# Low halves of expert 1's gate and up weights written by GpSimd instead of VectorE

**Trace summary.** One profiled execution on the slowest core, in us unless ns is written; L12 is line 12 of the kernel. 1 busy time (PEld: TensorE's weight loads), 2 busy tenths in 40 slices (PEclk: granted clock), 3 DMA queues, 4 the chain that ended last, 5 costly groups with the idle time before them and its releaser, 6 DMA issues. The chain is left out here.

```text
span 897.9 us, 16425 instructions
## 1 busy us (share of the span) xinstructions
PE 785.7 (88%) x6255; PEld 495.7 (55%) x6255; DVE 563.9 (63%) x924; ACT 440.5 (49%) x852; POOL 247.9 (28%) x168
## 2 busy tenths in 40 slices
PE   4999989859899999986899999987199999998884
PEld 3666634335456653423456666634188878776641
DVE  6643559767354452128777877355858777787748
ACT  6432012456763321226567766443236767876723
POOL 3112986730225000002000100000132554434304
PEclk9999989979999999988999999988589999999998
DMA  9415794701013357893111111135569899999764
GB/s 315 104 51 147 250 299 144 241 0 48 0 51 98 83 175 248 258 303 133 47 48 72 71 51 68 49 119 208 170 217 338 298 280 307 303 336 342 219 210 189
DMA packets 98691, 154.70 MB, mean 172 GB/s; under 512 B 13573, under 2 KB 63301, under 8 KB 98610
## 3 DMA queue, kind: packets, MB, share of 16 engines
q1 hardware_dynamic: 91266, 132.97, 44.5%
q0 software_dynamic: 5728, 16.94, 7.5%
q10 hardware_dynamic: 1616, 3.70, 1.1%
HBM read 128.97 MB, written 27.48 MB: 174 GB/s over the span
## 5 line engine op out<-in xcount | busy, mean ns | idle before, releaser
L922 POOL TENSOR_TENSOR kv<-kv,gt 128x1024 f32<-128x1024 f32 x32 | 79.7, 2518 | 51.5 <-DMA kv<-in_cache_k 51.5
L2369 PE MATMUL ps<-hT_reg,w_reg 128*128 128x344 f16 x280 | 86.6, 309 | 0.0
L2371 PE MATMUL ps<-hT_reg,w_reg 128*128 128x344 f16 x280 | 86.5, 309 | 0.0
L2370 PE MATMUL ps<-hT_reg,w_reg 128*128 128x344 f16 x280 | 86.5, 309 | 0.0
L950 POOL TENSOR_TENSOR rst<-rst,neghalf 128x1 f32<-128x1 f32 (+3 forms) x27 | 24.7, 917 | 215.0 <-DVE rst L1883 215.0
L986 POOL DMA_INDIRECT sum_scratch<-kv,dest x23 | 60.6, 2636 | 78.2 <-DMA sum_scratch<-kv,dest 72.4
L2369 PE MATMUL ps<-w_reg,hT_reg 128*128 128x512 f16 x192 | 73.3, 382 | 1.9 <-ACT kv L1164 1.9
L2370 PE MATMUL ps<-w_reg,hT_reg 128*128 128x512 f16 x192 | 73.0, 380 | 0.0
L2371 PE MATMUL ps<-w_reg,hT_reg 128*128 128x512 f16 x192 | 73.0, 380 | 0.0
L1902 DVE TENSOR_REDUCE mxs<-ps 128x1 f32<-128x640 f32 (+7 forms) x48 | 45.7, 952 | 32.7 <-PE ps L2742 32.6
L1329 ACT ACTIVATE hT_reg<-ps,mxn 128x128 f32<-128x128 f32 (+7 forms) x64 | 47.1, 740 | 18.5 <-DVE mxn L1903 17.1
(11 more groups left out here) (437 smaller groups left out, 2071.6 us busy)
## 6 DMA issues: line engine op xcount, KB each, us to landing
kv<-in_cache_k SPq DMA_DIRECT2D x64, 256.0 KB, 3.2
w_reg<-in_w_gate SPq DMA_DIRECT2D x16, 1024.0 KB, 6.9
w_reg<-in_w_up SPq DMA_DIRECT2D x16, 1024.0 KB, 13.4
w_reg<-in_w_down SPq DMA_DIRECT2D x16, 1024.0 KB, 14.3
w_reg<-in_w_in SPq DMA_DIRECT2D x12, 1024.0 KB, 7.1
mix_reg<-in_cache_v SPq DMA_DIRECT2D x32, 256.0 KB, 3.1
kv<-in_cache_v SPq DMA_DIRECT2D x32, 256.0 KB, 3.0
mix_reg<-in_x_prompt SPq DMA_DIRECT2D x8, 512.0 KB, 8.5
```

Source lines behind the costliest of these rows:

```text
L922: pool.tensor_tensor(pg, pg, qbc[:, b % 2].unsqueeze(1).to_broadcast([P, 2, 512]), ALU.mult).then_inc(s_kq, 1)
L2369: pe.matmul(out, lh, rh, start=start, stop=False)
L2370: pe.matmul(out, lh, rl, start=False, stop=False)
L2371: return pe.matmul(out, ll, rh, start=False, stop=stop)
```

**Old kernel.**

- time, median of 3: 895.69 us
- profiled execution: 899.62 us, span 897.9 us
- TensorE busy: 785.7 us (88%)
- VectorE busy: 563.9 us (63%)
- ScalarE busy: 440.5 us (49%)
- GpSimd busy: 247.9 us (28%)
- 668 to 683 us: TensorE busy, DMA share: 14.93 of 15.00 us, 0.99

**Reference program.**

```python
def hier_moe(h, w_rg, b_rg, w_re, b_re, w_gate, w_up, w_down):
    ...
    gates = jnp.sum(jax.nn.one_hot(ids, N_EXPERTS, dtype=jnp.float32) * w2[..., None], axis=1)
    hid = jax.nn.silu(jnp.einsum('td,edf->tef', t, w_gate)) * jnp.einsum('td,edf->tef', t, w_up)
    hid = hid * gates[..., None].astype(hid.dtype)
    out = jnp.einsum('tef,efd->td', hid, w_down)
    return out.reshape(B, L, D)
```

**Patch.** ScalarE, after it has written each high half of expert 1's gate and up, also writes the float32 weight back over itself, times 64. GpSimd then computes each low half as a plain subtraction, after the gathers for experts 0 and 1 and before the wait for the end of the routing and the gathers for experts 2 and 3. VectorE no longer splits these two matrices; before its first weight split in slot 0 it waits until GpSimd's two are done, so that the count in `s_mlo` keeps its meaning.

```diff
+            def split_first(done, s, part):
+                dst, src, hi = expert_parts(s, 1)[part]
+                pool.tensor_tensor(dst, src, hi, ALU.subtract).then_inc(done, 1)
+
...
             gather(0)
             gather(1)
+            for part in range(2):
+                pool.wait_ge(s_mh2, part + 3)
+                split_first(s_mlo, 1, part)
             pool.wait_ge(s_route, 1)
             gather(2)
             gather(3)
...
             split_down(0, 16)
-            split_gate_up(1, 0)
-            split_gate_up(1, 1)
+            act.wait_ge(s_mw[1], 32)
+            for dst, src, _ in expert_parts(1, 0)[0:2]:
+                act.activation(dst, src, ACT.Copy, scale=SC)
+                act.activation(src, src, ACT.Copy, scale=SC).then_inc(s_mh2, 1)
             for e in range(2):
                 read_tokens(e, 0)
                 read_tokens(e, 2)
...
+                if e == 0:
+                    dve.wait_ge(s_mlo, 4)
                 if e + 2 < NE:
                     split_gate_up(e + 2, 0)
                     split_gate_up(e + 2, 1)
...
             read_tokens(1, 1)
             read_tokens(1, 3)
-            split_gate_up(1, 0)
-            split_gate_up(1, 1)
             for e in range(NE):
                 slot(e)
```

**Estimate beforehand.** The prediction took TensorE's 0.80 us wait for expert 1's low halves as all the move could directly remove. With 0.7 us given back, 895.7 less 0.1 and a little for calmer transfers gave 895.3 us, range 892.3 to 898.6.

**Effect.** The edit cost 1.0% of the run time.

| | before | after |
|---|---|---|
| median | 896.56 us (894.09 to 899.62, 6 runs) | 903.27 us (901.70 to 907.13, 6 runs) |
| ratio of the runs, 95% interval | | 1.0103 [1.0077, 1.0130] |
| span of the profiled execution | 897.9 us | 901.4 us |

The medians differ by 6.7 us, and the ratio says 9.2 (0.0103 x 896.56). The ratio takes in all 39 runs of the changed kernel, whose median is 906.08 us, and the table's median only six of them. Both times lie well above the forecast of 895.3 us and outside its range.

The account below looks back on a forecast made before the run.

Parts of the forecast that it names:

- GpSimd is free for the new work: After its fourth gather, 648.02 us, GpSimd was idle; two subtracts of 5.0 us each would end about 658.1, before 666.6.
- the 0.8 us: At expert 1's start, TensorE's 0.80 us wait for VectorE's low halves was all the move could directly take away.
- 0.7 given back: TensorE, starting expert 1 earlier, meets the unchanged chain of ScalarE's copy and VectorE's low half for expert 2: 0.7 us lost.
- calmer transfers: A little taken off the time beyond the net 0.1 us, from 895.7 to 895.3 us in all.
- ScalarE's extra copies: Two in-place copies, each about as long as its 1.81 us copy, would fall into ScalarE's 15.61 us of idle time.
- The way to slower that was named: Expert 2's gather, delayed to about 658.1, lands after about 676 us: about 900 us; slower overall had chance 0.12.

**Why the prediction was wrong.**

**The main cause.** GpSimd's two 128x2048 subtracts were put beside the tail of the routing on VectorE. Beside them, 8.08 us long together, a VectorE subtraction of 128x16 with two operands in SBUF stood still: 8.64 us instead of 0.17. The routing's tail, the copies of expert 0's tokens behind it, and so the first product of expert 0 came later by 7.1 us (19.40 us after the first gather was issued, instead of 12.29); the rest of the hold fell into waits that VectorE had there anyway. The change costs 6.7 us by the medians in one comparison (903.27 against 896.56) and 7.8 us in another (903.99 against 896.19). With the same two subtracts started only after the routing, and the rest of the change kept, the first product came at 11.92 us and the kernel took 0.9980 [0.9947, 1.0013] of the time before.

**The step that failed** is "GpSimd is free for the new work", by which the pair was to run beside the routing at no cost. Its queue was empty, and its work did end in time (654.2 us, forecast 658.1; 4.04 us for each subtract, forecast 5.0). But the step priced the new work only on its own engine, and asked of VectorE only whether it would wait for the result. VectorE was in the middle of the routing's chain at that moment, and that chain decides when the experts can start. The kernel before already showed this in its timeline at 130 us. Here are the two rows, one for each engine:

```profile
129.57 6.72 POOL L922 TENSOR_TENSOR kv<-kv,gt 128x1024 f32<-128x1024 f32 x2 [3.37 <-DMA kv<-in_cache_k]
...
130.15 3.92 DVE L1572 SCALAR_TENSOR_TENSOR w_reg<-w_reg 128x2048 f16<-128x2048 f32 x1 [2.69 <-ACT w_reg L1051]
```

Two multiplies that take 2.35 us each when undisturbed took 6.72 us, and VectorE's split of 128x2048 took 3.92 us instead of the 2.28 us that the same shape takes elsewhere in that trace. The average of 2.52 us for GpSimd's multiply, from which the prediction estimated the subtract, hides this.

The Trainium skill, "SBUF — State Buffer", section "Who interferes with whom", states it as a rule: a VectorE instruction with two SBUF inputs and a GpSimd instruction that reads SBUF exclude each other, and the one that comes second waits for the whole of the first. By that rule the routing's small subtraction waits for a whole 128x2048 operation. The traces agree on the length, with 4.64 us beside one such operation of 4.07 us. They also show the exception that the page makes for VectorE instructions with at most one SBUF input: copies out of PSUM kept their 0.59 us in the midst of GpSimd's work. On who comes second they differ: the record of the held subtraction begins 0.5 us before that of GpSimd's first subtract (645.58 against 646.09), which leaves room for its 0.17 us, and yet it was held.

**Where the 0.8 us went** was forecast rightly: 0.8 us saved at expert 1, 0.7 given back at the chain for expert 2. TensorE no longer waited 0.8 us for expert 1's low halves, and met the chain through ScalarE's and VectorE's work for expert 2 again: from the end of expert 1's gate and up to that of expert 2's it took 15.76 us before (676.15 to 691.91 by ScalarE's first operation of each slot), 16.54 us in the changed kernel (681.50 to 698.04) and 16.56 us with the two subtracts started after the routing (674.01 to 690.57). In the changed kernel TensorE waits there twice for VectorE, 0.39 and 0.55 us. What was gained was given back. The further 0.3 us that the forecast took off for calmer transfers has no row behind it, and no run shows it: with the two subtracts started after the routing, where the loss is absent, the ratio's interval of 0.9947 to 1.0013 is far too wide for that.

**ScalarE's extra copies** cost nothing that shows, as forecast: its 15.61 us of idle time shrank by 3.66 us to 11.95.

**TensorE's clock** added to the delay in one of the two traces of the changed kernel. From the first product to the end of gate and up of expert 0 it took 12.55 us at a granted clock of 0.81, where the kernel before took 11.63 us at 0.88 and the changed kernel on the second chip 11.59 us, also at 0.88. This part goes with the execution and not with the change.

**The way to slower that was named**, the gather of expert 2 landing too late beside the earlier load of expert 3, did not come about. That load did start earlier (336 GB/s between 655 and 668 us, 207 before), but TensorE's only wait for gathered tokens between 600 and 780 us was the 2.7 us for expert 0 that the kernel before has as well. The outcome was slower by another way, through an engine that the prediction had taken as a spectator.

**The exclusion of the other causes** rests on two runs. In the kernel before with three such subtracts merely added, with no earlier load and no extra copies, the small subtraction took 12.65 us and the time was 1.0102 [1.0065, 1.0140] of before. With two added it took 8.63 us and the first product came at the same 19.40 us as in the changed kernel. At the end of gate and up of expert 2 this kernel stood 7.0 us behind the kernel before, the changed kernel 7.1 and 8.1 us in its two traces (the larger one with the lower clock right behind the first product). Its total, 1.0037 [0.9999, 1.0075], lay below that of the changed kernel, on a chip where all but one of 25 runs of the kernel before ranged over 8.0 us. So the hold and the delay up to expert 2 are shown to a few tenths of a microsecond, and their weight in the total only to within a few microseconds: why the two added subtracts cost less in the total than the change is not settled.

**What to carry to other kernels.**

Before work moves to GpSimd, look at what VectorE does in that stretch. If VectorE's operations there take two operands from SBUF and lie on the chain of waits, the move can cost nearly the whole length of the GpSimd operations, however small those of VectorE are: here 7.1 us for 8.08 us of subtracts, through an operation of 0.17 us. A free queue is no free engine. A better place here was where VectorE reads PSUM or has slack: the same two subtracts, started 8.9 us after the first gather issue instead of 5.4 (behind the routing), cost nothing that could be measured. And an average of many executions of a line hides such collisions; compare single rows of the same shape.

**What the runs showed of the hardware.**

- The hold did not end with the GpSimd operation that was running: with two queued back to back the small subtraction took 8.63 us, with three 12.65 us, so VectorE got no turn between them. With GpSimd waiting for a semaphore between the two, VectorE was let in after 4.62 us, did an operation of one operand in 0.17 us, and was then held again for 4.08 us. The Trainium skill, "SBUF — State Buffer", section "Who interferes with whom", has the second wait for a whole instruction; here it was the whole run of queued ones. In all six traces with a held subtraction its record begins 0.5 us before GpSimd's first subtract, while the issue of the fourth gather was still under way. Beside such an issue alone, in the kernel before, it took 0.17 us. When VectorE's request came in the midst of the first subtract (653.20 us, the first having begun at 650.42), it did get its turn between the two. What decides between these cases was not tried.
- GpSimd's issue of a gather slowed as well beside VectorE's splits. In the kernel before, the first issue for expert 3 took 2.95 us while two splits ran from 662.84 us; in the changed kernel, with no split there, it took 1.03 us. The rows, the first of before and the second of the changed kernel:

```profile
663.08 2.95 POOL L974 DMA_INDIRECT hT_reg<-h_scratch,tok  x1 [3.84 <-PE ps L2864]
...
669.15 1.03 POOL L978 DMA_INDIRECT hT_reg<-h_scratch,tok  x1 [4.74 <-PE ps L2873]
```

  The first issue for expert 2 took 2.88 and 2.89 us beside a split in these two kernels, and 1.03 us with the subtracts started after the routing, where no split ran beside it. So the issue of an indirect DMA took about 1.9 us longer beside a VectorE operation with two SBUF inputs. That the one holds up the other is read from rows that go together; no run was made to isolate it.
